# Reordering the first projection slabs and computing 32 gate features in full precision

**Trace summary.** One profiled execution on the slowest core, in us unless ns is written; L12 is line 12 of the kernel. 1 busy time (PEld: TensorE's weight loads), 2 busy tenths in 40 slices (PEclk: granted clock), 3 DMA queues, 4 the chain that ended last, 5 costly groups with the idle time before them and its releaser, 6 DMA issues.

```text
span 1314.0 us, 20798 instructions
## 1 busy us (share of the span) xinstructions
PE 1261.0 (96%) x8336; PEld 1003.8 (76%) x8336; DVE 703.7 (54%) x828; ACT 543.0 (41%) x731; POOL 532.2 (41%) x244
## 2 busy tenths in 40 slices
PE   5999999888899999999999999999999999999997
PEld 3777766677787877788888888888776777777876
DVE  7888756757659532336225133154467855443742
ACT  5333263344353433543223122135343458886242
POOL 4443322720157732264444444445534332223444
PEclk9999999999999999999999999999999999999999
DMA  6571111110054221122222222222422321112322
GB/s 223 159 230 65 65 49 48 65 35 4 5 176 160 96 81 49 49 96 96 97 96 96 97 97 96 98 97 98 150 90 85 99 88 49 65 65 71 98 91 79
DMA packets 35098, 119.91 MB, mean 91 GB/s; under 512 B 4544, under 2 KB 4672, under 8 KB 34624
## 3 DMA queue, kind: packets, MB, share of 16 engines
q1 hardware_dynamic: 29232, 104.73, 23.9%
q10 hardware_dynamic: 5776, 13.90, 3.4%
HBM read 111.01 MB, written 2.10 MB: 86 GB/s over the span
## 4 chain that ended last, share of the span: by engine, by line
PE 78%; DVE 14%; ACT 4%; issue 2%; ACTq 1%; DMA 1%; POOL 0%; DVEq 0%; SPq 0%
PE banks L1393 20%; PE banks L1394 20%; PE banks L1395 20%; DVE y_mid L840 2%; DVE tmp L840 1%; PE banks L1856 1%; PE banks L1414 1%; PE banks L1872 1%; PE banks L1416 1%; PE banks L1415 1%; PE banks L1961 1%; DVE qk L840 1%; PE banks L1946 1%; DVE a_lo L848 1%; DVE yk L840 1%
## 5 line engine op out<-in xcount | busy, mean ns | idle before, releaser
L344 POOL TENSOR_TENSOR w_lo<-w_raw,w_hi 128x1024 fp32r<-128x1024 f32 x145 | 354.0, 2442 | 536.4 <-ACT w_hi L407 536.2
L407 ACT ACTIVATE w_hi<-w_raw 128x1024 fp32r<-128x1024 f32 x145 | 153.8, 1061 | 333.4 <-PE banks L1395 213.3
L1393 PE MATMUL banks<-a_hi,w_hi 128*128 128x512 f32 x584 | 235.3, 403 | 15.3 <-DVE a_lo L848 13.3
L1395 PE MATMUL banks<-a_hi,w_lo 128*128 128x512 f32 x616 | 241.1, 391 | 0.0
L1394 PE MATMUL banks<-a_lo,w_hi 128*128 128x512 f32 x584 | 228.6, 391 | 0.0
L1395 PE MATMUL banks<-b_hi,w_lo 128*128 128x512 f32 x384 | 149.5, 389 | 0.0
L1393 PEld LDWEIGHTS banks<-a_hi,w_hi 128*128 128x128 f32 x584 | 110.2, 189 | 49.6 <-issue 17.1
L840 DVE TENSOR_TENSOR x_res<-banks,x_res 128x512 f32<-128x512 f32 x62 | 42.9, 692 | 180.5 <-PE banks L1395 178.5
L1395 PEld LDWEIGHTS banks<-a_hi,w_lo 128*128 128x128 f32 x616 | 116.2, 189 | 24.9
L344 POOL TENSOR_TENSOR w_lo<-w_raw,w_hi_mlp 128x1024 fp32r<-128x1024 f32 x36 | 87.3, 2426 | 106.4 <-ACT w_hi_mlp L407 106.4
L1394 PEld LDWEIGHTS banks<-a_lo,w_hi 128*128 128x128 f32 x584 | 110.5, 189 | 21.7 <-issue 0.7
(11 more groups left out here) (376 smaller groups left out, 2366.7 us busy)
## 6 DMA issues: line engine op xcount, KB each, us to landing
w_raw<-in_weights SPq DMA_DIRECT2D x189, 512.0 KB, 3.2
x_in<-in_x SPq DMA_DIRECT2D x4, 512.0 KB, 7.0
rot<-qk ACTq DMA_DIRECT2D x32, 64.0 KB, 2.1
decay<-in_decay ACTq DMA_DIRECT2D x1, 2048.0 KB, 8.8
x_res<-in_x ACTq DMA_DIRECT2D x4, 512.0 KB, 5.6
consts<-in_consts SPq DMA_DIRECT2D x1, 1209.0 KB, 12.1
q_twice<-q_twice ACTq DMA_DIRECT2D x8, 128.0 KB, 3.5
k_stack<-qk_lo ACTq DMA_DIRECT2D x8, 128.0 KB, 3.9
```

The costliest lines, as they stand in the source:

```text
L344: nc.gpsimd.tensor_tensor(o, a, b, op).then_inc(S(name), 1)
L407: return nc.scalar.activation(o, a, f, **kw)
L1393: mm(o, high[:, w], hi[:, kc, :], start=kc == first, stop=False)
L1395: done = mm(o, w_lo[:, s % 4, w], hi[:, kc, :], start=False, stop=kc == last)
```

**Timings so far.**

| What | Before |
|---|---|
| median of 3 runs | 1317.97 us (1314.72 to 1320.16) |
| the profiled execution's own time | 1315.84 us |
| span of the profile | 1314.0 us, 20798 instructions |
| TensorE matmuls busy | 1261.0 us (96%) |
| VectorE, ScalarE, GpSimd busy | 703.7, 543.0, 532.2 us |
| chain that ended last | PE 78%, DVE 14%, ACT 4% |
| high part of a slab, L407 on ScalarE | 1061 ns |
| low part of a slab, L344 on GpSimd | 2442 ns |

**Task.**

```python
h = rmsnorm(x, norm_mix[l])
p = h @ w_in[l]                      # 1024 x 3872
y_ret = retention_mixer(p[..., :RET_PROJ], positions, ret_gn_w[l], ret_gn_b[l])
y_rwkv = rwkv7_mixer(p[..., RET_PROJ:], rwkv_mu[l], ...)

def retention_mixer(p, positions, gn_w, gn_b):
    q, k, v, g = jnp.split(p, 4, axis=-1)
    q = rope(q.reshape(B, S, RET_HEADS, HEAD_DIM), positions)
    k = rope(k.reshape(B, S, RET_HEADS, HEAD_DIM), positions) * (HEAD_DIM ** -0.5)
    y = retention_chunkwise(q, k, v)            # causal scores with decay, times v
    return jax.nn.silu(g) * head_group_norm(y, gn_w, gn_b, GN_EPS_RET)

def rwkv7_mixer(p, mu, ...):
    p = token_shift(p, mu)
    r, k, v, w_lr, a_lr, g_lr = jnp.split(p, ...)   # 512, 512, 512, 64, 64, 160 wide
    g = jax.nn.sigmoid(g_lr) @ g_up
    ...
```

**Change tried.** The value slabs come first (slabs 0 to 3), each as its two parts of x arrive, and the scores' query and key slabs follow in the order q0, k0, q1, k1 and so on (slabs 4 to 11). The first scores come behind slab 10, one slab before the last key slab (slab 11). ScalarE copies each query or key tile out of PSUM into `raw`, SyncE makes the swap transfers from `raw`, and the factor 1/rms is multiplied into cosine and sine, so that rotary has three VectorE operations for a tile where it had four. The padded slab is gone: its 32 features come from 32 full-precision products of 32 weight columns by 128 tokens, each group of 128 tokens in its own quarter of PSUM's partitions. The values are centred for each head on VectorE (`v_mean`), and the four centring products of the retention output on TensorE are gone. All squares of x are taken on ScalarE and summed on VectorE, and one product with ones is left of two.

```diff
-S_RQ, S_RK, S_RV = 0, 4, 8
-S_WA, S_G0, S_G1 = 12, 13, 14
-S_K, S_R, S_V, S_RG = 15, 19, 23, 27
-S_RET = S_RV + 4
+S_RV, S_QK = 0, 4
+S_WA, S_G0 = 12, 13
+S_K, S_R, S_V, S_RG = 14, 18, 22, 26
+S_RET = S_QK + 6
...
+        def qk_taken(i):
+
+            return i + 1 if i < 2 else S_QK + i + 1
+
+        def head_tile(i):
+
+            return i // 2 + NF * (i % 2)
+
+        def heads(a):
+
+            return a.rearrange("p (h e) -> p h e", e=HD)
...
-                if s == 0:
-                    for i in range(4):
-                        load_x(i)
+                if s < 2:
+                    load_x(2 * s)
+                    load_x(2 * s + 1)
                 if s == 1:
                     sp.dma_start(pos[:], ins["pos"]).then_inc(S("pos_loaded"), 16)
                 if s == 3:
                     sp.dma_start(consts[:, n_first:], ins["consts"][:, n_first:]).then_inc(S("masks_loaded"), 16)
                     sp.dma_start(lora[:], ins["lora"]).then_inc(S("masks_loaded"), 16)
                     sp.dma_start(g_up[:], ins["g_up"]).then_inc(S("masks_loaded"), 16)
-            with sp.Fori(1, NSLAB // 4) as r:
+            for s in range(4, 16):
+                sp.wait_ge(S("slab_done"), s - 3)
+                sp.dma_start(w_raw[:, s % 4, :], W[s]).then_inc(S(f"w_loaded{s % 4}"), 16)
+                i = s - 4 - S_QK
+                if 0 <= i < 8:
+                    sp.wait_ge(S("raw_ready"), i + 1)
+                    if i >= 2:
+                        sp.wait_ge(S("rope_done"), i - 1)
+                    for r in range(0, P, HD // 2):
+                        o = r ^ (HD // 2)
+                        sp.dma_start(rot[o:o + HD // 2, i % 2, :], raw[r:r + HD // 2, i % 2, :]).then_inc(S(f"rot_loaded{i % 2}"), 16)
+            with sp.Fori(4, NSLAB // 4) as r:
                 for k in range(4):
                     sp.wait_ge(S("slab_done"), r * 4 + (k - 3))
                     sp.dma_start(w_raw[:, k, :], W[r * 4 + k]).then_inc(S(f"w_loaded{k}"), 16)
@@ -343,23 +368,11 @@
             def mul(o, a, b, name, op=ALU.mult):
                 nc.gpsimd.tensor_tensor(o, a, b, op).then_inc(S(name), 1)
 
-            def x_squares(kc):
-                pool.wait_ge(S(f"x_loaded{kc // 2}"), 16)
-                mul(sq_in[:, kc, :], x_in[:, kc, :], x_in[:, kc, :], "x_sq_pool")
-
             for s in range(NSLAB + 2):
 
                 if s < NSLAB:
                     pool.wait_ge(S("w_hi_ready"), s + 1)
...
+            act.dma_start(g_in[:], ins["g_in"]).then_inc(S("first_loaded"), 16)
             act.wait_ge(S("dve_step"), 1)
             load_table(copy)
-            act.wait_ge(S("first_loaded"), 32)
+            act.wait_ge(S("first_loaded"), 48)
             split_hi(0)
             for kc in range(KC):
                 x_hi(kc)
-            split_hi(1)
-            for kc in range(N_POOL_SQ, KC):
+                if kc == 3:
+                    split_hi(1)
+            split_hi(2)
+            for kc in range(KC):
                 x_squares(kc)
-            act.wait_ge(S("ssq_done"), 1)
-            actv(rstd[:], psum[7][:], sqrt, bias=C("eps6"), scale=1.0 / DM).then_inc(A("rms_ready"), 1)
 
             def exps(f):
 
@@ -448,33 +462,33 @@
                 actv(e_neg[:, f, :], bi[:], exp, scale=-1.0).then_inc(A("act_step"), 1)
...
-            def swap_halves(j):
-
-                act.wait_ge(S("tile_taken"), j + 1)
-                if j >= 2:
-                    act.wait_ge(S("rope_done"), j - 1)
-                for r in range(0, P, HD // 2):
-                    o = r ^ (HD // 2)
-                    act.dma_start(rot[o:o + HD // 2, j % 2, :], qk[r:r + HD // 2, j, :]).then_inc(S(f"rot_loaded{j % 2}"), 16)
+            def raw_tile(i):
+
+                act.wait_ge(S("slab_done"), S_QK + i + 1)
+                if i >= 2:
+                    act.wait_ge(S(f"rot_loaded{i % 2}"), 16 * 4 * (i // 2))
+                actv(raw[:, i % 2, :], psum[(S_QK + i) % 2][:], copy).then_inc(A("raw_ready"), 1)
...
             for s in range(S_MK):
-                split_hi(s + 2)
-                if s == 1:
-                    swap_halves(0)
-
+                i = s - S_QK
+                if 0 <= i < 8:
+                    raw_tile(i)
+                if s > 0:
+                    split_hi(s + 2)
+                if s == 2:
+                    act.wait_ge(S("ssq_done"), 1)
+                    act.dma_start(w0[:], ins["w0"]).then_inc(S("decay_loaded"), 16)
+                    act.dma_start(decay[:], ins["decay"]).then_inc(S("decay_loaded"), 16)
+                    actv(rstd[:], psum[7][:], sqrt, bias=C("eps6"), scale=1.0 / DM).then_inc(A("rms_ready"), 1)
                     act.wait_ge(S("angle_ready"), 1)
                     actv(sin_r[:], trig[:, 0, :], ACT.Sin).then_inc(A("act_step"), 1)
                     actv(trig[:, 1, :], trig[:, 0, :], ACT.Sin, scale=0.5).then_inc(A("sines_ready"), 1)
-                if s == S_RV:
-                    act.dma_start(w0[:], ins["w0"]).then_inc(S("decay_loaded"), 16)
-                    act.dma_start(decay[:], ins["decay"]).then_inc(S("decay_loaded"), 16)
-                if 1 <= s < S_RV:
-                    swap_halves(s)
-                if 3 <= s < 11:
-                    ret_hi(s - 3)
-                if 4 <= s < 12:
-                    ret_stack(s - 4)
+                if 2 <= i < 10:
+                    ret_hi(i - 2)
+                if 3 <= i < 11:
+                    ret_stack(i - 3)
                 if s > S_RG:
                     silu(s - S_RG - 1)
                 if s in (S_RET + 2, S_RET + 4, S_RET + 6, S_RET + 8):
                     f = (s - S_RET) // 2 - 1
                     act.wait_ge(S("y_ret_step"), f + 1)
-                    actv(qk[:, f, :], psum[6 + f % 2][:], copy).then_inc(A("y_ret_out"), 1)
-                if s == S_G1:
-                    act.wait_ge(S("low_ready"), 1)
+                    actv(qk[:, 4 + f, :], psum[6 + f % 2][:], copy).then_inc(A("act_step"), 1)
+                    actv(qk[:, f, :], psum[6 + f % 2][:], square).then_inc(A("y_ret_out"), 1)
...
-                if s == S_PREP + 3:
-                    for f in range(NF):
-                        act.wait_ge(S("gn_cent_done"), f + 1)
-                        actv(qk[:, 4 + f, :], psum[2 + f][:], copy).then_inc(A("act_step"), 1)
-                        actv(qk[:, f, :], psum[2 + f][:], square).then_inc(A("gn_sq"), 1)
...
+            gain = params[:, par["norm_mix"][0]:par["norm_mix"][1]].unsqueeze(2).broadcast_to([P, KC, 32])
+            tt(g_in[:], g_in[:], gain, ALU.mult).then_inc(D("g_in_ready"), 1)
             for kc in range(KC):
                 x_lo(kc)
-            for kc in range(N_POOL_SQ + 1, KC):
+            for kc in range(1, KC):
                 x_square_sum(kc)
...
+            def rope(i):
+
+                j = head_tile(i)
+                dve.wait_ge(S(f"rot_loaded{i % 2}"), 16 * 4 * (i // 2 + 1))
+                step(tt(tmp[:, 0, :], rot[:, i % 2, :], sin_r[:], ALU.mult))
                 tt(qk[:, j, :], qk[:, j, :], tmp[:, 0, :], ALU.add).then_inc(D("rope_done"), 1)
 
...
-            mixed = [(low, 0), (low, 1), (low, 2)] + [(d, f) for d in (kk, rx, vx) for f in range(NF)]
-            for s in range(S_MK):
-                if S_RV <= s < S_WA - 1:
-                    if s == S_RV:
-                        rope(7)
-                    if s < S_RV + 3:
-                        ret_lo(s - 3)
-                    continue
+            mixed = [(low, 0), (low, 1)] + [(d, f) for d in (kk, rx, vx) for f in range(NF)]
+            for s in range(S_QK, S_MK):
                 dve.wait_ge(S("slab_done"), s + 1)
                 bank = psum[s % 2]
-                if s < S_RV:
-                    tt(qk[:, s, :], bank[:], rstd[:], ALU.mult).then_inc(D("tile_taken"), 1)
-                    if s == 0:
-
-                        step(stt(trig[:, 1, :], trig[:, 3, :], -c1, trig[:, 1, :], ALU.mult, ALU.add))
-                        step(stt(trig[:, 1, :], trig[:, 3, :], c1 - two_pi, trig[:, 1, :], ALU.mult, ALU.add))
-                        ts(trig[:, 0, :], trig[:, 1, :], -3.1415925, 3.1415925, ALU.max, ALU.min).then_inc(D("angle_ready"), 1)
-                    if s == 1:
-                        dve.wait_ge(S("sines_ready"), 1)
-                        step(tt(trig[:, 2, :], trig[:, 1, :], trig[:, 1, :], ALU.mult))
-                        step(ts(cos_r[:], trig[:, 2, :], -2.0, 1.0, ALU.mult, ALU.add))
-                    if s >= 1:
-                        rope(s - 1)
-                    if s >= 3:
-                        ret_lo(s - 3)
-                    if s == 5:
+                i = s - S_QK
+                if i < 8:
+                    dve.wait_ge(S("raw_ready"), i + 1)
+                    tt(qk[:, head_tile(i), :], bank[:], cos_r[:], ALU.mult).then_inc(D("tile_taken"), 1)
+                    if i >= 1:
+                        rope(i - 1)
+                    if i >= 2:
+                        ret_lo(i - 2)
```

(146 more changed lines are left out.)

29 lines of the change are left out of this document (10 added, 19 removed).

**After the run.** Run time stayed within half a per cent, down by 0.42%.

| | Before | After |
|---|---|---|
| median | 1317.97 us (11 runs, 1314.72 to 1321.09) | 1314.15 us (11 runs, 1309.98 to 1316.17) |
| ratio to before | | 0.9958 (95% interval 0.9948 to 0.9969) |
| span of the profile | 1314.0 us | 1309.3 us |
| TensorE busy in the profile | 1261.0 us | 1256.6 us |

The ratio is worth 5.5 us (4.1 to 6.9), faster, but less than half of the 12.4 us forecast.

What follows compares the result with a forecast made beforehand. TensorE was taken to bound the kernel where the change acts, except at the start. Terms 5.7 + 0.9 + 5.7 + 3.6 - 2.0 - 1.5 = 12.4 us saved gave 1305.5 us, between 1299 and 1311.5.

Steps and rivals of the forecast that it cites:

- start: value slabs follow x, one square product fewer, small products added: Kernel start: following x's arrival saves 5.7 us, one square product fewer 0.9 us, small products added cost 2.0 us.
- padded slab gone: After the start, on TensorE: dropping the padded slab saves 5.7 us.
- four centring products gone from TensorE: Later, on TensorE's chain: removing the four centring products saves 3.63 us, entered as 3.6 us.
- VectorE and the longer chain of the weight splits: Slabs: VectorE's added means and centring plus ScalarE's longer chain together cost 1.5 us.
- That TensorE bounds this part: Where the change acts, except the start: TensorE, busy for all of 150 to 180 us, sets the time.
- the price of VectorE's work: Value means and centring on VectorE: some 7 us at 0.7 us an operation, beside 17.57 of 20 us busy.
- late VectorE holding back tiles: Slower case: ScalarE's copy and late VectorE delay weight splits and score tiles 1.5 us over 14 slabs; slower has chance 0.04.
- The longer chain of the weight splits: ScalarE's copy ahead of each weight split lengthens its chain from 1.06 + 2.44 us to about 5, against 5.7 a slab.
- The small full-precision products: 32 products of 128 columns, 1.8 us in quarters to 7.3 one after another: 3.5 us taken, 1.5 hidden, 2.0 cost.

**Why the kernel gained 5.5 us and not 12.4.**

**Main cause.** In the stretch of query and key slabs VectorE sets the pace, and TensorE waits for it. VectorE needs about 6.0 us for a tile there where TensorE needs 5.44 us for a slab, because one of its operations on two SBUF inputs stands still during GpSimd's 2.4 us pass for the slab's low part (a hold), 2.84 us instead of 0.70. TensorE waits 8.1 us for VectorE between 58 and 112 us, and its clock falls behind the longest wait, for 1.5 us more. With GpSimd's passes cut to 8 of 1024 columns in this stretch (the rest of the low part left out, TensorE's work the same), all of these waits were gone and the kernel took 1303.6 us instead of 1314.2, a ratio to the kernel before of 0.9885 against 0.9958 (9.6 us, between 5.8 and 13.4). The same cut in the kernel before the change gave 0.9989 (0.9975 to 1.0002), next to nothing. So the holds are not new; what is new is that nothing absorbs them.

Why nothing absorbs them is in part argued. Before the change the four value slabs stood between the last query and key tiles and the retention scores, and VectorE, which is behind TensorE in the rotary stretch of both kernels, had idle time ahead of the scores (1.54 and 1.59 us). In the changed kernel these slabs come first, query, key and score work follow without a break, and a block for the values (7.1 us, 3.9 us of it new) stands ahead of most of it and makes VectorE a slab late. The block has its part: with the centring alone back on TensorE the first wait fell from 3.0 to 0.4 us, and 5.3 of 8.1 us of waits were left. What the move of the value slabs is worth by itself no run shows.

The steps of the forecast, one by one:

| Step | Forecast | Measured |
|---|---|---|
| start: value slabs follow x, one square product fewer, small products added | 5.7 + 0.9 - 2.0 = 4.6 us | 3.9 us (fifth slab at 38.42 instead of 42.33 us) |
| padded slab gone | 5.7 us | 5.4 us (24 matmuls at 0.227 us) |
| four centring products gone from TensorE | 3.6 us | 3.63 us, the time of the products in the chain before; 3.2 us between the traces of two runs that differ in the centring alone |
| VectorE and the longer chain of the weight splits | -1.5 us | -7.7 us: 8.1 + 1.5, less 1.9 us that the kernel before waited between 58 and 112 us |
| sum | 12.4 us | 5.3 us, to be set beside 5.5 us by the ratio |

- **That TensorE bounds this part** was read from 150 to 180 us of the kernel before, where it holds, and carried over to 40 to 100 us. There the profile of the kernel before already showed VectorE busy for 17.57 of 20 us (40 to 60 us), with an operation of 2 us and more in most slabs among those of 0.7. The changed kernel shows TensorE at 16.59 and 15.31 of 20 us there and VectorE at 18.32 and 17.89.
- **The step that failed is the price of VectorE's work.** It was taken at 0.7 us an operation, and the slack by the busy time of one stretch. The held operations were left out, though one stands in the work of six of the eight query and key tiles and costs 1.1 to 2.2 us, and so was the question which stretch had let VectorE catch up. The mechanism (late VectorE holding back tiles) was named in the forecast; its term was mis-sized, 1.5 us against a net 7.7.
- **The longer chain of the weight splits** (a copy on ScalarE ahead of each, 0.6 us) cost nothing: TensorE waited for no low part between 24 and 112 us.
- **The small full-precision products** cost what was thought. Eight of 128 columns, each group in its quarter of the partitions, take 0.58 us, 0.57 ns a column against 1.77 for a product into all partitions. By the page "TensorEngine Tiling (Array Packing)" of the Trainium skill, section "Key Properties", tiles of the array work in parallel; the trace agrees, with a factor of 3.1 here.
- **The centring** left 3.63 us of TensorE's work behind and put about 3.9 us on VectorE in its worst stretch. Put back on TensorE alone, it gave 1314.65 us, a ratio of 0.9965 where the change has 0.9958, so the move gains nothing that the times can show. With GpSimd's passes cut short as well, putting it back cost 2.7 us by the medians (1306.3 against 1303.6 us), with overlapping intervals, and 3.2 us by the traces of the two kernels.
- **The sum of VectorE's work sets the waits, not its order.** With the centring spread over four slabs the waits stayed at 7.9 us. The kernel took 1316.1 us, 2.0 us more by the median and by the trace, with a second stretch of slow matmuls behind one of the waits. With the scores one slab later, the wait before the second scores grew from 4.2 to 6.4 us, against my expectation, and the kernel took 1313.6 us, too scattered (1306.9 to 1316.8) to tell from the changed kernel.
- **The rest of the kernel** is as before: at the first product of the recurrent mixer the changed kernel is 5.24 us ahead (248.05 instead of 253.29 us), at the end of the span 4.7 us. The last 0.5 us was not looked into.

**What to carry to other kernels.**

Before work is put closer together, find the stretch in which the second engine catches up now; a block that asks nothing of that engine is slack even when it looks like a mere piece of the bottleneck's work. Price an engine's work by the durations in the stretch itself, the long ones among them too: a price of 0.7 us an operation hid one of up to 2.9 in most slabs, and with it the whole margin (6.0 against 5.44 us). Work moved off the bottleneck onto the engine that is about to become it gained nothing here, whichever way it was spread.

**What the runs showed of the hardware.**

- An operation of VectorE on two SBUF inputs that began 0.11 us behind a GpSimd pass of 2.40 us took 2.84 us and ended 0.55 us behind it; at other times it takes 0.70. Reductions and products that read PSUM went through beside such passes at 0.7 to 0.8 us. The scaling of 128 x 32 means, which takes 0.19 us without a pass beside it (with GpSimd's passes cut short), took 1.02 beside one. Some operations with one SBUF tensor are held as well: the scaling of 128 x 512 numbers for the cosine took 2.50 us beside a pass where the kernel before has 0.43, and a cast of 128 x 1024 numbers 2.71 us beside a pass and 0.69 elsewhere.
- Behind a wait of 4.19 us the matmuls came 0.43 us apart instead of 0.23 (1.2 instead of 2.4 GHz), for about 3.5 us in the changed kernel and, with the centring back on TensorE, for 6 us behind a wait of the same length. Behind a wait of 3.00 us in the changed kernel they came at 0.23, but with the centring spread they came at 0.43 behind one of 2.01 us, for 3.7 us. So the length of the wait alone does not tell whether the clock falls.
- Thirty-two full-precision products of 32 weight columns cost TensorE about 2.8 us in all (1.08 us for the first eight, at the start of the kernel, and 0.58 for each eight behind them), where the padded slab for the same features had cost 5.4.
